# One low part in four by a negated copy and an accumulating transfer, and the first gates loaded between the two v halves

### What is the reference?

```python
def peer_ffn(x, wq, keys, u_tab, v_tab):
    xt = x.reshape(T, D)                      # T = 512, D = 1024
    q = jnp.einsum('td,dn->tn', xt, wq).reshape(T, PEER_HEADS, 2, PEER_HALF)
    s1 = jnp.einsum('thd,hkd->thk', q[:, :, 0], keys[0])
    s2 = jnp.einsum('thd,hkd->thk', q[:, :, 1], keys[1])
    ...
    top_s, pos = lax.top_k(cand, PEER_TOPK)   # 8 heads x 16 experts
    eidx = jnp.take_along_axis(cidx, pos, axis=-1)
    gate = jax.nn.softmax(top_s, axis=-1)
    ...
        hidden = jax.nn.gelu(jnp.einsum('td,thkd->thk', xb, u_tab[eb]))
        return jnp.einsum('thk,thkd->td', gb * hidden, v_tab[eb])
```

### What was edited?

In the routing stage, of each group's four chunks the last (number 3) no longer gets its low part from GpSimd's subtraction. ScalarE writes the negated, rounded copy of u into `ul`, and GpSimd issues a DMA that reads the same chunk of u from DRAM and adds it to `ul` on the way; GpSimd signals `u_low` right behind the issue, and TensorE also waits for the transfer itself (`added`). At the start of the experts stage, the load of the first gates is put before the load of the second half of v, instead of behind it.

```diff
--- before.py
+++ after.py
@@ -45,6 +45,7 @@
 NTB = TD // TB
 AHEAD_ROUTE = 12
 AHEAD_SPREAD = 6
+ADDED = 3
 SPLIT_AHEAD = 2
 MADE_FIRST = 2
 NG_AHEAD = AHEAD_ROUTE + AHEAD_SPREAD
@@ -1249,6 +1250,8 @@
         self.load_next, self.groups = load_next, groups
         self.next_in = [sem(f"{next_stage}_u_in{r}") for r in range(2)]
         self.next_high, self.next_low, self.next_mm = (sem(f"{next_stage}_{n}") for n in ("u_high", "u_low", "h_mm"))
+        self.negated = sem(f"{stage}_negated")
+        self.added = sem(f"{stage}_added")
         self.hid = sb(ctx, f"ahead{first}_hid", [P, EC, TD])
         self.u_in = [sem(f"{stage}_u_in{r}") for r in range(2)]
         self.h_out = [sem(f"ah{first}_h_out{r}") for r in range(2)]
@@ -1313,6 +1316,17 @@
         act.wait_ge(self.next_in[c // (EC // 2)], 16)
         act.wait_ge(self.h_mm, EC * self.groups + c + 1)
         self.nc.scalar.activation(self.uh[:, c], self.ur[:, c], ACT.Copy).then_inc(self.next_high, 1)
+
+    def negate(self, act, n):
+
+        self.nc.scalar.activation(self.ul[:, ADDED], self.ur[:, ADDED], ACT.Copy, scale=-1.0).then_inc(self.negated, 1)
+
+    def low_by_transfer(self, pool, n):
+
+        pool.wait_ge(self.negated, n + 1)
+        pool.dma_start(self.ul[:, ADDED], self.a["peer_u"][self.layer, NG_FULL + self.first + n, :, ADDED],
+                       accum_op=ALU.add).then_inc(self.added, 16)
+        self.nc.gpsimd.engine_nop().then_inc(self.u_low, 1)
 
     def low_in_pieces(self, pool, n, c):
 
@@ -1498,7 +1512,10 @@
                     if chunk == GATHER_AT:
                         for m in range(RING):
                             far.gather(pool, m)
-                    ahead.low_in_pieces(pool, chunk // EC, chunk % EC)
+                    if chunk % EC == ADDED:
+                        ahead.low_by_transfer(pool, chunk // EC)
+                    else:
+                        ahead.low_in_pieces(pool, chunk // EC, chunk % EC)
                 ahead.low_for_next(pool, 0)
 
             @block.tensor
@@ -1530,6 +1547,8 @@
                         score(SCORE_AT[chunk])
                     if chunk in TURN_AT:
                         turn(TURN_AT[chunk])
+                    if chunk % EC == ADDED:
+                        pe.wait_ge(ahead.added, 16 * (chunk // EC) + 16)
                     ahead.multiply(pe, chunk // EC, chunk % EC)
                 ahead.multiply_for_next(pe, 0)
 
@@ -1546,6 +1565,8 @@
                     ahead.gelu(act, n, c)
                     if n + 1 < AHEAD_ROUTE:
                         ahead.high(act, n + 1, c)
+                        if c == ADDED:
+                            ahead.negate(act, n + 1)
                     elif c == 0:
                         ahead.high_for_next(act, 0)
 
@@ -1577,6 +1598,7 @@
                 keep_scores(0)
                 for c in range(LEAD, EC):
                     ahead.high(act, 0, c)
+                ahead.negate(act, 0)
                 for c in range(LEAD):
                     gelu_and_next(act, 0, c)
                 for chunk in range(LEAD, CHUNKS):
@@ -2007,10 +2029,10 @@
                 for signal, value in hidden_stored:
                     sp.wait_ge(signal, value)
                 load_v(0, 0)
-                load_v(0, 1)
                 for signal, value in gates_stored:
                     sp.wait_ge(signal, value)
                 load_gates(0)
+                load_v(0, 1)
                 load_u(2)
                 load_gates(1)
                 load_v(1, 0)
```

### What did one profiled run look like?

How to read it: one execution, slowest core, us unless ns; L and a number is a source line. 1 busy time by engine, 2 the same in 40 slices (tenths; PEclk the granted TensorE clock), 3 DMA queues, 4 the chain that set the end, 5 groups by cost and what they waited for, 6 DMA issues and landing times. The chain is left out here.

```text
span 3728.3 us, 54120 instructions
## 1 busy us (share of the span) xinstructions
PE 3671.1 (98%) x20266; PEld 3254.1 (87%) x20266; DVE 2765.3 (74%) x4663; ACT 1489.8 (40%) x2178; POOL 1101.9 (30%) x934
## 2 busy tenths in 40 slices
PE   9999999999999999999999999999999999999999
PEld 7878888899998999878888787888999989998887
DVE  5256635698889888898863566357979798888997
ACT  3254522344763333233322545223447633333332
POOL 1000000287005555554100000002870065555541
PEclk9999999999999999999999999999999999999999
DMA  4312524254789999999832225242547899999996
GB/s 159 117 61 73 172 85 153 85 196 163 223 273 377 360 361 339 360 397 390 309 131 96 74 69 173 76 153 104 184 163 239 277 380 366 355 346 355 409 388 239
DMA packets 323831, 860.22 MB, mean 231 GB/s; under 512 B 21056, under 2 KB 119360, under 8 KB 298432
## 3 DMA queue, kind: packets, MB, share of 16 engines
q1 hardware_dynamic: 249920, 589.39, 44.4%
q0 software_dynamic: 73728, 268.47, 18.9%
HBM read 763.41 MB, written 94.37 MB: 230 GB/s over the span
## 5 line engine op out<-in xcount | busy, mean ns | idle before, releaser
L97 PE MATMUL bank<-xT_low,u_high 128*128 128x384 f32 (+1 forms) x2144 | 729.2, 340 | 11.6 <-ACT hid L2140 4.3
L99 PE MATMUL bank<-xT_high,u_low 128*128 128x384 f32 (+1 forms) x2144 | 723.0, 337 | 0.0
L98 PE MATMUL bank<-xT_high,u_high 128*128 128x384 f32 (+1 forms) x2144 | 722.6, 337 | 0.0
L1321 POOL TENSOR_TENSOR u_low<-merged,u_high 128x256 fp32r<-128x256 f32 x376 | 321.5, 891 | 1035.5 <-DVE u_low L1297 966.5
L97 PE MATMUL bank<-v_low,w_high 128*128 128x512 f32 x1536 | 598.5, 390 | 3.2 <-DVE v_low L2240 3.0
L99 PE MATMUL bank<-v_high,w_low 128*128 128x512 f32 x1536 | 598.1, 389 | 0.0
L98 PE MATMUL bank<-v_high,w_high 128*128 128x512 f32 x1536 | 598.1, 389 | 0.0
L1372 POOL DMA_INDIRECT far_rows<-peer_u_rows_dram,far_index x256 | 373.1, 1457 | 656.8 <-DVE far_dots L1378 607.7
L1372 POOL DMA_INDIRECT far_rows<-peer_v_dram,far_index x256 | 388.3, 1517 | 340.0 <-DVE x_far L1396 290.6
L2152 ACT ACTIVATE v_high<-v_raw 128x1024 fp32r<-128x1024 f32 x256 | 257.1, 1052 | 456.8 <-PE bank L99 397.0
L97 PEld LDWEIGHTS bank<-xT_low,u_high 128*128 128x128 f32 x2144 | 403.2, 188 | 20.2 <-ACT hid L2140 4.6
(11 more groups left out here) (471 smaller groups left out, 6766.6 us busy)
## 6 DMA issues: line engine op xcount, KB each, us to landing
merged<-peer_u_dram SPq DMA_DIRECT2D x128, 1024.0 KB, 7.9
v_raw<-peer_v_dram SPq DMA_DIRECT2D x128, 1024.0 KB, 9.0
gates_scratch<-stage SPq DMA_DIRECT2D x24, 2048.0 KB, 8.7
G<-gates_scratch SPq DMA_DIRECT2D x64, 768.0 KB, 8.4
hidden_scratch<-ahead_hid SPq DMA_DIRECT2D x72, 384.0 KB, 3.2
hid<-hidden_scratch SPq DMA_DIRECT2D x36, 768.0 KB, 8.5
mg_raw<-w_merge_dram SPq DMA_DIRECT2D x28, 768.0 KB, 4.1
merged<-w_in_dram SPq DMA_DIRECT2D x20, 1024.0 KB, 6.6
```

The source lines that it names most:

```text
L97: nc.tensor.matmul(out, lh, rl, start=first, stop=False)
L98: nc.tensor.matmul(out, lh, rh, start=False, stop=False)
L99: return nc.tensor.matmul(out, ll, rh, start=False, stop=last)
L1321: ins = pool.tensor_tensor(self.ul[:, c, k:k + 2], self.ur[:, c, k:k + 2], as_f32(self.uh[:, c, k:k + 2]), ALU.subtract)
```

### What were the times without the change?

| | before |
|---|---|
| time, median of 3 runs | 3723.91 us (3722.39 to 3726.34) |
| the profiled execution's own time | 3729.97 us |
| its span in the profile | 3728.3 us |
| PE (TensorE matmul) busy | 3671.1 us, 98% |
| DVE (VectorE) busy | 2765.3 us, 74% |
| ACT (ScalarE) busy | 1489.8 us, 40% |
| POOL (GpSimd) busy | 1101.9 us, 30% |
| granted TensorE clock | 0.999 |

### What was predicted before the run?

The prediction took TensorE to bound the routing stage. Removing 3.0 us of waits for GpSimd's low parts and 1 us through the gates gave 4 us less, 3720 us, range 3712 to 3738 us.

### Faster or slower?

Slower: a run takes 0.52% more time than it did.

The changed kernel took 3744.96 us (median; 3739.61 to 3748.76), the kernel before 3723.91 us: ratio 1.0052, 95% interval 1.0040 to 1.0064. It is slower by about 21 us.

The account below looks back on a forecast made before the run.

Parts of the forecast that it names:

- TensorE bounds the stage, so little can be won: Routing stage: TensorE needs about 4.16 us per chunk of eight triples and rarely stands, so the change can win little.
- 3.0 us of waits for GpSimd's low parts go: Routing stage: GpSimd has slack again with one chunk in four moved, removing TensorE's 3.0 us of waits.
- About 1 us from the gates: Start of experts: earlier gates remove VectorE's 0.70 us stand and perhaps some of 4.3 us behind it; 1 us in all.
- The transfer has 8.8 us from its issue, and makes it, being alone in its queue: Routing stage: of 12.5 us until TensorE wants the buffer, 8.8 us remain for the transfer, expected to suffice.
- Except perhaps right behind the gathers: Routing stage: the one exception allowed, that the transfer might land late right behind the gathers; no size given.
- The other side: 1 us at each of 24 chunks, 3745 us: Routing stage: transfers landing only after 9.8 us make TensorE stand 1 us per chunk, about 3745 us; slower given 0.22.

### Why the forecast of no change was wrong

The change was forecast at 3720 us, 4 us under the kernel before; it took 3744.96 us, 21 us more. The main cause is that TensorE now waits for accumulating transfers that land too late: 13.5 us of waits in 12 places, and none of it in the kernel before. Two steps of the forecast failed: the time that the transfer takes to land (4 below), and the late issue, which was named and given no term in the sum (5 below). With the transfers made short (overwriting instead of adding, which leaves the subtraction out) and that of chunk 19 (each chunk is 128 experts) issued ahead of five gathers instead of behind them, the wait was 0.4 us and the time 3724.79 us, that of the kernel before.

1. *TensorE bounds the stage, so little can be won.* Right, and nothing was won. The argument has a second side: where TensorE hardly waits, every late operand is lost time.

2. *3.0 us of waits for GpSimd's low parts go.* They went from the profile, but were no gain to count on. With only the gates moved, and the routing stage untouched, the profile had no such wait either. Two waits of one execution were taken for a steady cost. Nor did GpSimd have slack everywhere: at the end of the stage its low parts of two chunks took 11.41 us (first layer), and the last chunk's transfer was issued 6 us after it could have been in either layer. That cost 1.7 and 1.5 us.

3. *About 1 us from the gates.* Too small to be seen: that edit alone measured 0.9999 of the kernel before (0.9990 to 1.0009). One wait at the start of the experts became shorter and another longer.

4. *The transfer has 8.8 us from its issue, and makes it, being alone in its queue.* This step failed, in the size of the transfer's latency. The time allowed was nearly right: where such a transfer landed 10.1 us after its issue, TensorE lost about 0.55 us, so some 9.5 us were there (an estimate from one chunk). But the transfer took 10.1 us (median), beyond it. Alone on its queue it was not alone on the engines. Its issue follows the activation of one chunk, the same event that lets SyncE send off the first half of the next group's u, and the signal that GpSimd gives at the issue lets the second half go. So 2 MB of loads start within about 1.1 us of the transfer on either side, and the change itself has moved the second half closer. Where the loads brought half the bytes the median was 7.7 us and the time 3724.01 us; where the transfer overwrote instead of adding it was 7.8 us. When the first half had been under way for longer, the adding transfer landed in 5.6 to 6.5 us. The estimate had a row of the same bytes (gathers, 9.8 us) and one of twice the bytes (loads, 5.3 us) and trusted the lower one; neither row was of a transfer that adds, and neither started against 2 MB of loads. The Trainium skill, "DMA: Bandwidth & Descriptors", section "Queues, rings and completion order", says that each DMA engine takes turns between the queues that have work for it; the trace fits that, with two queues and 10.1 us against 7.7 us when one of them carries less, but it shows nothing of the turns themselves.

5. *Except perhaps right behind the gathers.* Right as a place, and left without a price: with no term in the sum, it was over half of the loss. GpSimd issues in order, so the transfer of chunk 19, the first behind the five gathers, was issued at 800.5 us though its negated copy was done at 796.6 us, and it landed in 12.1 us. TensorE stood 4.1 us (3.5 us in the second layer); then some 3.4 us passed at 1.2 GHz instead of 2.4. Together that chunk cost 6.0 and 5.2 us in the two layers. With the gathers moved two chunks later and nothing else, the time was 3733.15 us, 12 us less.

6. *The other side: 1 us at each of 24 chunks, 3745 us.* The mechanism named there, transfers that land after TensorE wants them, is the one that happened, but that its time was met is luck. The loss was spread otherwise: 11 us on two chunks and 3 us on the last chunk of each layer, all four issued late, and some 6 us on the other twenty. The row that it rested on was near by chance too: 9.8 us was the median of five gathers queued behind one another, of which the first landed in 4.7 us and the last in 10.4 us.

How the rest divides between adding and sharing wasn't settled further: with medians of 7.7 and 7.8 us there was hardly a wait outside the chunk behind the gathers, and with 10.1 us there were ten, so taking away either is enough for those chunks and neither is the sole cause. Whether it would have been enough to hold back the second half of u, by signalling it later, no run shows.

### What carries over to other kernels?

Work moved from an engine to a DMA becomes latency: set the time from its issue to its use against landings in the same stretch, and look for what else the same event, or the issue's own signal, sends off at that moment. On an in-order queue, put an issue that something waits for ahead of those that nothing needs soon; here moving five gathers two chunks later was worth 12 us. And before counting a small wait as a gain, see whether another execution has it.

### What did the runs show of the hardware?

- A transfer that adds in flight took more of the DMA engines than one that overwrites: a packet of 4 KB took 0.33 us (median) against 0.17 us, 12.6 MB raised the software queue's share by 1.9 points against 1.2, and at its quickest a transfer of 512 KB landed in 5.7 us against 4.4 us (first layer).
- The same adding transfer landed 9.5 to 10.5 us after its issue when 1 MB of loads had been sent about 1.1 us ahead of it, and 5.6 to 6.5 us after it when they had been sent 2.5 us or more ahead, though another 1 MB of loads followed the issue as closely in both cases.
- Two waits of TensorE, of 4.1 and 3.5 us, were each followed by a stretch of about 3.4 us at 1.2 GHz, worked out from the granted clock of 0.72 in a window of six microseconds; TensorE lost about 1.6 and 1.3 us more by it. The length of the wait alone doesn't tell whether the clock falls: a wait of 2.3 us in the kernel before (ended at 1128.0 us) was followed by a granted clock of 0.50 from 1128.8 to 1132.2 us, and one of 2.3 us in the changed kernel (ended at 1210.1 us) by 1.00.
